# Two transformer blocks on one core: the adaLN modulation by halves, with query latents between them

### What is the reference?

```python
def rmsnorm(x, g):
    xf = x.astype(jnp.float32)
    y = xf * lax.rsqrt(jnp.mean(xf * xf, axis=-1, keepdims=True) + NORM_EPS)
    return (y * g.astype(jnp.float32)).astype(x.dtype)

def adaln(cond, w_mod, b_mod):
    return jnp.split(jax.nn.silu(cond) @ w_mod + b_mod, 6, axis=-1)

def modulate(h, shift, scale):
    return h * (1 + scale) + shift
...
        sh1, sc1, g1, sh2, sc2, g2 = [m[:, None, :] for m in adaln(c, w_mod[l], b_mod[l])]
        csh1, csc1, cg1, csh2, csc2, cg2 = adaln(c_ctx, w_mod[l], b_mod[l])
        hx = modulate(rmsnorm(x, norm_attn_g[l]), sh1, sc1)
        hc = modulate(rmsnorm(ctx, norm_attn_g[l]), csh1, csc1)
        kn_c, kr_c, v_c, nk_c, nv_c = mixer_keys_values(hc @ w_in[l][:, Q_COLS:], kv_a_norm_g[l], w_ukv[l])
        proj = hx @ w_in[l]     # columns: 384 query latents (ql), 512 naq, 256+32 kvl and rope keys, 512 nak, 512 nav
        q_m, nq = mixer_queries(proj[..., :Q_COLS], q_a_norm_g[l], w_uq[l])   # rmsnorm(ql) @ w_uq
```

### Which lines change?

The first four `w_mod` loads come in the order 0, 2, 1, 3, so that the first two hold shift and scale of feature tiles 0 to 3 and the other two those of 4 to 7. Two loads now share one PSUM bank (the second writes the rows shifted by two), are copied once and picked by one set of four products. The query weights are loaded in two halves of 0.75 MB by feature tiles: the first ahead of `w_mod`, the second behind its fourth load; the third `w_mod` load goes to a free part of `arena`. The latent products of feature tiles 0 to 3 (36 matmuls) run on TensorE between the second and the third `w_mod` load, those of 4 to 7 behind the fourth. The squares of the context are made on ScalarE, added over the 8 feature tiles on VectorE in three steps, and summed over partitions by one matmul instead of eight. Products with a zero operand (bf16, 512 columns) are put ahead of and behind the waits: 20 in all. `naq` goes ahead of `kvl`, and the context's norm behind the first products. Slots of the later loads move by one.

```diff
-L_QL, L_KVL, L_NAQ, L_NAK, L_NAV, L_UQ, L_UKV = range(4, 11)
+L_QL, L_MOD, L_NAQ, L_KVL, L_NAK, L_NAV, L_UQ, L_UKV = 0, 1, 5, 6, 7, 8, 9, 10
+MOD_ORDER = (0, 2, 1, 3)
...
-        return (3, 4, 5, 2,  3, 4, 5, 3, 4, 5, 3,  4, 5, 3, 4, 5, 3, 4, 5,  3, 4)[n]
+        return (3,  4, 5, 2, 4,  5, 3, 4, 5, 3, 4,  5, 3, 4, 5, 3, 4, 5, 3,  4, 5)[n]
...
-PROD = ([("ql", i, "AD"[i % 2]) for i in range(3)] + [("kvl", 0, "D"), ("kvl", 1, "A"), ("kr", 0, "D")]
-        + [("naq", i, "AD"[i % 2]) for i in range(4)]
+PROD = ([("ql", i, "AD"[i % 2]) for i in range(3)] + [("naq", i, "AD"[i % 2]) for i in range(4)]
+        + [("kvl", 0, "D"), ("kvl", 1, "A"), ("kr", 0, "D")]
...
+        def home(n):
+            return arena[:, 4096:8192] if n == L_MOD + 2 else ring[:, slot_of(n), :]
...
-            for n in range(4):
-                issue(n, w_mod[n])
+            def query_weights(half, done):
+                cols = slice(half * KD // 2 * QL, (half + 1) * KD // 2 * QL)
+                sp.dma_start(home(L_QL)[:, cols], w_in_part("ql")[0][:, cols]).then_inc(done, 16)
+
+            query_weights(0, ql_landed)
+            issue(L_MOD, w_mod[MOD_ORDER[0]])
+            issue(L_MOD + 1, w_mod[MOD_ORDER[1]])
             sp.dma_start(ctxT, ctxT_d).then_inc(in_ctx, 16)
-            issue(L_QL, *w_in_part("ql"))
+            issue(L_MOD + 2, w_mod[MOD_ORDER[2]])
+            issue(L_MOD + 3, w_mod[MOD_ORDER[3]])
+            query_weights(1, landed[slot_of(L_QL)])
+            issue(L_NAQ, *w_in_part("naq"))
             issue(L_KVL, *w_in_part("kvl"))
             sp.dma_start(con[:, CON_FIRST:NCON], con_d[:, CON_FIRST:NCON]).then_inc(in_rest, 16)
-            issue(L_NAQ, *w_in_part("naq"))
             sp.dma_start(row[:, :], row_d.broadcast_to([P, NROW])).then_inc(in_row, 16)
             sp.dma_start(wr[:, :, :], wr_d).then_inc(in_row, 16)
             issue(L_NAK, *w_in_part("nak"))
...
-            nc.scalar.activation(hT[:, :, 0:T], xT[:, :, :], ACT.Square).then_inc(squares[0], 1)
+            nc.scalar.activation(hT[:, :, 0:T], xT[:, :, :], ACT.Square).then_inc(x_sq, 1)
+            def queries_to_hi(half):
+                act.wait_ge((ql_landed, landed[slot_of(L_QL)])[half], 16)
+                ks = slice(4 * half, 4 * half + 4)
+                for c in range(3):
+                    nc.scalar.activation(chunk_part(w_hi, CHUNK1, c)[:, ks, :], chunk_src(CHUNK1, c)[:, ks, :], ACT.Copy
+                                         ).then_inc((ql_hi, chunk_hi[0])[half], 1)
+
+            queries_to_hi(0)
             act.wait_ge(var, NORM_STEP[0] + 1)
             nc.scalar.activation(rstd[:, 0:T], rstd[:, 0:T], ACT.Sqrt).then_inc(std, 1)
...
+            def mod_copy(half):
+                act.wait_ge(mod_streamed, 2 * half + 2)
+                nc.scalar.activation(modp[:, half * 512:(half + 1) * 512], bank[4 + half], ACT.Copy).then_inc(mod_copied, 1)
+
+            def shift(s, ks):
+                for k in ks:
                     act.wait_ge(normed, NORMED[0] + KD * s + k + 1)
                     nc.scalar.activation(hT_hi[:, k, s * T:(s + 1) * T], hT[:, k, s * T:(s + 1) * T], ACT.Identity,
                                          bias=mod[:, k, s:s + 1]).then_inc(shifted, 1)
+
+            mod_copy(0)
+            shift(0, range(4))
+            act.wait_ge(in_ctx, 16)
+            nc.scalar.activation(hT[:, :, T:2 * T], ctxT, ACT.Square).then_inc(ctx_sq, 1)
+            act.wait_ge(var, NORM_STEP[0] + 2)
+            nc.scalar.activation(rstd[:, T:2 * T], rstd[:, T:2 * T], ACT.Sqrt).then_inc(std, 1)
+            mod_copy(1)
+            queries_to_hi(1)
+            shift(0, range(4, KD))
+            chunk_to_hi(0, CHUNK1, 3)
...
+                if n == 3:
+                    shift(1, range(KD))
...
-            pe.wait_ge(silu_c, 1)
-            def square_sum(part):
-
-                pe.wait_ge(squares[0], part + 1)
-                at = slice(part * T, (part + 1) * T)
-                for k in range(KD):
-                    last = nc.tensor.matmul(bank[7][:, at], ones, hT[:, k, at], start=(k == 0), stop=(k == KD - 1))
-                last.then_inc(sumsq, 1)
-
-            for half in range(4):
-                mod_stream(half, half)
-                if half == 0:
-                    pe.wait_ge(in_con, 16)
-                    square_sum(0)
-                else:
-                    mod_pick(half - 1)
-            mod_pick(3)
-            square_sum(1)
...
+            def latent_q(half):
+
+                for part, x in ((w_hi, hT_hi), (w_lo, hT_hi), (w_hi, hT_lo)):
+                    for c in range(3):
+                        if x is hT_hi:
+                            done = (ql_hi, chunk_hi[0])[half] if part is w_hi else (ql_lo, chunk_lo[0])[half]
+                            pe.wait_ge(done, c + 1)
+                        for k in range(4 * half, 4 * half + 4):
+                            if part is w_hi and c == 0:
+                                pe.wait_ge(shifted if x is hT_hi else shifted_lo, k + 1)
+                            last = nc.tensor.matmul(bank[c][:, 0:T], chunk_part(part, CHUNK1, c)[:, k, :], x[:, k, 0:T],
+                                                    start=(part is w_hi and x is hT_hi and k == 0),
+                                                    stop=(x is hT_lo and k == KD - 1))
+                        if x is hT_lo and half == 1:
+                            last.then_inc(prod_ready, 1)
+
+            zero = cs[:, 0, 47:48].bitcast(mybir.dt.bfloat16)[:, 0:1]
+
+            def clear(b):
+                return nc.tensor.matmul(bank[b][:, :], zero.broadcast_to([P, P]), zero.broadcast_to([P, 512]),
+                                        start=True, stop=False, skip_group_check=True)
+
+            def stay_awake(n, b):
+                for _ in range(n):
+                    clear(b)
+
+            pe.wait_ge(silu_c, 1)
+            pe.wait_ge(in_con, 16)
+            pe.wait_ge(x_sq, 1)
+            for k in range(KD):
+                last = nc.tensor.matmul(bank[7][:, 0:T], ones, hT[:, k, 0:T], start=(k == 0), stop=(k == KD - 1))
+            last.then_inc(sumsq, 1)
+            mod_stream(L_MOD, 4, 0, True, False)
+            mod_stream(L_MOD + 1, 4, 2, False, True)
+            stay_awake(3, 3)
+            mod_pick(0)
+            stay_awake(5, 3)
+            latent_q(0)
+            mod_stream(L_MOD + 2, 5, 0, True, False)
+            pe.wait_ge(ctx_added, 3)
+            nc.tensor.matmul(bank[7][:, T:2 * T], ones, hT[:, 0, T:2 * T], start=True, stop=True).then_inc(sumsq, 1)
+            stay_awake(4, 3)
+            mod_stream(L_MOD + 3, 5, 2, False, True)
+            stay_awake(3, 3)
+            mod_pick(1)
+            stay_awake(5, 3)
+            latent_q(1)
...
-            dve.wait_ge(sumsq, SUMMED[0] + 1)
-            V.tensor_scalar(rstd[:, 0:T], bank[7][:, 0:T], 1.0 / D, EPS, ALU.mult, ALU.add).then_inc(var, 1)
-            dve.wait_ge(std, NORM_STEP[0] + 1)
-            link(V.reciprocal(rstd[:, 0:T], rstd[:, 0:T]))
-            dve.wait_ge(in_ctx, 16)
-            V.tensor_tensor(hT[:, :, T:2 * T], ctxT, ctxT, ALU.mult).then_inc(squares[0], 1)
-            dve.wait_ge(mod_picked, 4)
-            dve.wait_ge(in_vec, 16)
-            link(V.tensor_tensor(mod[:, 0:16, :], bank[6][:, 0:32].rearrange("p (n c) -> p n c", c=2),
-                                 bc(v_("b_mod", 0, 16), 2, [P, 16, 2]), ALU.add))
-            link(V.scalar_tensor_tensor(A1[:, :, :], mod[:, 8:16, :], 1.0, bc(v_("g_attn", 0, 8), 2, [P, 8, 2]),
-                                        ALU.add, ALU.mult))
-            for s in range(2):
-                if s == 1:
-                    dve.wait_ge(sumsq, SUMMED[0] + 2)
-                    V.tensor_scalar(rstd[:, T:2 * T], bank[7][:, T:2 * T], 1.0 / D, EPS, ALU.mult, ALU.add
-                                    ).then_inc(var, 1)
-                    chunk_to_lo(0, CHUNK1, 3)
-                    dve.wait_ge(std, NORM_STEP[0] + 2)
-                    link(V.reciprocal(rstd[:, T:2 * T], rstd[:, T:2 * T]))
-                for k in range(KD):
-                    src = (xT, ctxT)[s][:, k, :]
-                    V.scalar_tensor_tensor(hT[:, k, s * T:(s + 1) * T], src, A1[:, k, s:s + 1],
+            def queries_to_lo(half, cs_=range(3)):
+                ks = slice(4 * half, 4 * half + 4)
+                for c in cs_:
+                    dve.wait_ge((ql_hi, chunk_hi[0])[half], c + 1)
+                    low_part(chunk_part(w_lo, CHUNK1, c)[:, ks, :], chunk_src(CHUNK1, c)[:, ks, :],
+                             chunk_part(w_hi, CHUNK1, c)[:, ks, :]).then_inc((ql_lo, chunk_lo[0])[half], 1)
+
+            def first_rstd(s):
+                at = slice(s * T, (s + 1) * T)
+                dve.wait_ge(sumsq, SUMMED[0] + s + 1)
+                V.tensor_scalar(rstd[:, at], bank[7][:, at], 1.0 / D, EPS, ALU.mult, ALU.add).then_inc(var, 1)
+                dve.wait_ge(std, NORM_STEP[0] + s + 1)
```

(127 more changed lines are left out.)

16 lines of the change are left out of this document (3 added, 13 removed).

### What does the profiler show before the change?

How to read it: one execution, slowest core, us unless ns; L and a number is a source line. 1 busy time by engine, 2 the same in 40 slices (tenths; PEclk the granted TensorE clock), 3 DMA queues, 4 the chain that set the end, 5 groups by cost and what they waited for, 6 DMA issues and landing times.

```text
span 825.6 us, 12042 instructions
## 1 busy us (share of the span) xinstructions
PE 783.1 (95%) x4708; PEld 561.0 (68%) x4708; DVE 396.3 (48%) x710; ACT 309.1 (37%) x564; POOL 21.5 (3%) x22
## 2 busy tenths in 40 slices
PE   4899999998998999999999998998799999999997
PEld 2588885444794544553555357886698999999885
DVE  0685504578744111110111136766546888888543
ACT  2443203555624101110110035644344666666443
POOL 0000020022000000000000000010000000000000
PEclk9899999999999999999999998999898999999999
DMA  9925022976359999999999993205200545576301
GB/s 380 416 116 211 15 87 102 350 283 248 114 211 383 393 420 422 422 422 422 422 422 423 420 431 134 104 0 205 102 27 17 202 191 203 197 291 237 141 1 51
DMA packets 22549, 198.89 MB, mean 241 GB/s; under 512 B 2512, under 2 KB 2896, under 8 KB 3952
## 3 DMA queue, kind: packets, MB, share of 16 engines
q1 hardware_dynamic: 21600, 194.80, 58.9%
q0 software_dynamic: 624, 3.28, 1.0%
q10 hardware_dynamic: 288, 0.30, 0.1%
HBM read 197.31 MB, written 1.05 MB: 240 GB/s over the span
## 4 chain that ended last, share of the span: by engine, by line
PE 83%; DVE 7%; ACT 5%; DMA 3%; issue 1%; DVEq 0%; SPq 0%; ACTq 0%
PE banks L1400 13%; PE banks L1040 8%; PE banks L1656 7%; PE banks L1426 7%; PE banks L1631 5%; PE banks L1639 5%; PE banks L1635 5%; PE banks L1365 4%; PE banks L1376 3%; DVE w_lo L1705 3%; PE banks L1188 2%; PE banks L981 2%; ACT w_hi L622 2%; DMA ring<-in_w_in 2%; PE banks L1197 2%; PE banks L1066 2%
## 5 line engine op out<-in xcount | busy, mean ns | idle before, releaser
L1705 DVE TENSOR_TENSOR w_lo<-ring,w_hi 128x1024 fp32r<-128x1024 f32 x119 | 144.9, 1224 | 93.4 <-ACT w_hi L622 47.1
L1400 PE MATMUL banks<-ring,att 128*64 128x512 f32 x512 | 111.3, 592 | 1.9 <-DVE att L2013 1.9
L1400 PEld LDWEIGHTS banks<-ring,att 128*64 128x64 f32 x512 | 36.8, 137 | 74.4 <-issue 74.4
L622 ACT ACTIVATE w_hi<-ring 128x1024 fp32r<-128x1024 f32 x53 | 54.9, 1053 | 41.5 <-PE banks L1040 28.9
L1426 PE MATMUL banks<-ring,att 128*64 128x512 f32 x256 | 56.7, 595 | 0.6 <-DVE att L2030 0.6
L2028 DVE TENSOR_TENSOR att<-att,banks 128x512 f32<-128x512 f32 x8 | 5.5, 688 | 98.7 <-PE banks L1400 98.7
L1631 PE MATMUL banks<-h_hi,w_hi 128*128 128x256 f32 x352 | 51.4, 286 | 0.3 <-ACT h_hi L916 0.3
L893 ACT ACTIVATE w_hi<-ring 128x1024 fp32r<-128x1024 f32 x44 | 46.2, 1052 | 13.2 <-PE banks L1639 13.2
L1639 PE MATMUL banks<-h_lo,w_hi 128*128 128x256 f32 x352 | 49.7, 284 | 0.0
L1635 PE MATMUL banks<-h_hi,w_lo 128*128 128x256 f32 x352 | 49.4, 283 | 0.0
L1631 PEld LDWEIGHTS banks<-h_hi,w_hi 128*128 128x128 f32 x352 | 46.0, 192 | 1.8 <-ACT h_hi L916 1.0
(11 more groups left out here) (341 smaller groups left out, 1383.1 us busy)
## 6 DMA issues: line engine op xcount, KB each, us to landing
ring<-in_w_down SPq DMA_DIRECT2D x33, 1024.0 KB, 11.4
ring<-in_w_gate SPq DMA_DIRECT2D x32, 1024.0 KB, 12.0
ring<-in_w_up SPq DMA_DIRECT2D x32, 1024.0 KB, 15.2
ring<-in_w_mod SPq DMA_DIRECT2D x12, 2048.0 KB, 9.3
ring<-in_w_up SPq DMA_DIRECT2D x11, 2048.0 KB, 7.7
ring<-in_w_in SPq DMA_DIRECT2D x8, 2048.0 KB, 13.2
ring<-in_w_down SPq DMA_DIRECT2D x5, 2048.0 KB, 10.8
ring<-in_w_out SPq DMA_DIRECT2D x4, 2048.0 KB, 7.9
```

Source lines behind the costliest of these rows:

```text
L622: nc.scalar.activation(chunk_part(w_hi, chunk, c), chunk_src(chunk, c), ACT.Copy).then_inc(chunk_hi[stage], 1)
L1400: last = nc.tensor.matmul(bank[2 + j][CAP * e:CAP * (e + 1), :], xs[:, k, CAP * e:CAP * (e + 1)], slot(n + e, KD)[:, k, :], start=(k == 0) ...
L1705: return V.tensor_tensor(dst, src, high.bitcast(F32), ALU.subtract)
```

### What were the times without the change?

| what | value |
|---|---|
| median time of 3 runs | 824.59 us |
| profiled execution, its own time | 827.35 us |
| its span in the trace | 825.6 us |
| TensorE busy (span) | 783.1 us (95%) |
| VectorE, ScalarE busy | 396.3 us (48%), 309.1 us (37%) |
| TensorE busy in 0 to 20, 20 to 30, 30 to 40 us | 8.19, 8.88, 8.31 us |
| TensorE busy in each 10 us from 40 to 110 us | 10.00 us |
| granted clock in 20 to 30, 30 to 40, 40 to 50, 50 to 60 us | 0.83, 1.00, 0.83, 1.00 |
| DMA, 0 to 20, 20 to 30, 30 to 40 us | 379, 417, 424 GB/s |
| constants `con` (first part), issue to landing | 10.6 us |
| `w_mod` loads: the first, waited for until | 11.8 us |

### What was expected?

Loads bound the start up to 37 us, query weights landing last at 33.51 us, then TensorE. The next projection, about 5 us earlier than at 49.10 us, should carry nearly whole to 819.5 us, range 814.5 to 824.5 us.

### What happened to the run time?

Change in run time: -0.41%.

The changed kernel took 823.62 us, the kernel before 827.27 us (medians of 20 runs each); the ratio is 0.9959, 95% interval 0.9943 to 0.9974, which is 3.4 us of 827.27. On two other chips the same kernel came to 0.9975 (0.9953 to 0.9998) and 0.9978 (0.9955 to 1.0002). The kernel before had a median of 824.59 us in the 3 runs that the prediction could see. Two single executions far above all others, of 893.13 us and 4396.68 us, are left out of the ratios.

The account below looks back on a forecast made before the run.

Parts of the forecast that it names:

- TensorE's head start would be about 5 us: Start of the kernel: second half of latents ends about 44 us, so the next projection starts about 5 us before 49.10 us.
- the gain is the overlap: Query latents at the start: 36 of the 72 matmuls run between the loads instead of all behind the last query weights.
- the zero products add about as much as they fill: TensorE at the start: zero products add about the time of the context's eight matmuls, where it would mostly wait.
- The fear that a falling clock takes the gain: Waits between latent halves: clock falls, streams take 3.43 us, products half speed; costs 8 us; no chance of its own.
- The 828 us named for it: Whole kernel: time forecast if the clock falls between the halves, costing 8 us instead of giving 5.
- what TensorE finishes early reaches the end nearly whole: Projections to kernel end: TensorE is gapless through the projections from 37 us, so the lead of about 5 us nearly all arrives.
- TensorE's 83% of the chain: Whole span: TensorE carries 83% of the chain and DMA 3%, given as the ground for the lead reaching the end.
- the carry from the projections to the end: Behind the projections: the lead of about 5 us should reach the kernel's end nearly whole.
- within 1% as held likeliest: Whole kernel: chance 0.75 for within 1%, 0.2 for faster by over 1%, 0.05 for slower by over 1%.

### Why the gain came, and why it was smaller than forecast

**The main cause of the outcome** is a lead at the start that is partly given back by a side effect of the change. The next projection, the first product behind the query latents, starts at 42.7 us in place of 47.8 to 49.1 us, about 5 us earlier. A table of constants that became two columns wider slows two GpSimd additions in the first attention from 3.8 to 4.5 us and the VectorE work beside them. That costs about 1.5 to 2 us: TensorE's wait for that work is 1.6 to 1.9 us longer, and runs compared at the same mean granted clock are 1.3 us (changed kernel) and 1.6 us (kernel before) slower with the wider table. With the old table and all else of the change the kernel was at 0.9938 and 0.9946 of the kernel before (4.5 to 5.1 us less), with the wider one at 0.9959, 0.9975 and 0.9978 (1.8 to 3.4 us less).

**That TensorE's head start would be about 5 us: right, but by luck in its parts.** The forecast had the first half of the latents ending near 30.5 us, the fourth stream near 35.5 us and the second half starting at 38.3 us; the trace has 28.8, 34.0 and 37.5 us. The second half took 5.2 us for a forecast of 5.5. It came to 42.7 us instead of 44, set against a kernel before whose start in another trace was 47.8 instead of 49.1 us.

**That the gain is the overlap: half right.** With both halves of the latents behind the fourth stream, and all else of the change kept, the next projection started at 45.0 us. The overlap is worth 2.3 us. Another 2.8 us come from starting at 36.2 us with half of the operands ready: 1.0 us from the earlier start, and 1.8 us as the 72 matmuls take 8.8 us and not the 10.6 us that they took in the kernel before where its clock was up.

**That the zero products add about as much as they fill: missed.** The forecast gave them no worth of their own. Without them TensorE stood idle for 1.7 us ahead of each half, the granted clock fell to 0.79 to 0.87 in stretches where it had been 1.00, the next projection started 2.7 us later and the whole gain was gone (826.63 us, kernel before 824.23 us, changed kernel on the same chip 822.98 us). In the kernel before, 20 such products in its own waits changed nothing that can be measured (ratio 0.9993). The fear that a falling clock takes the gain was the right one, and these products are what kept it away. Its price was not: the streams kept their 1.92 us and the start lost 2.7 us and not 8. The 828 us named for it also does not follow from 8 us lost, which would be 832.6 us by the base of 824.59 us. The Trainium skill's page "TensorE: Matmul & The Clock Gate", section "HAM oscillation — how this bites in real kernels", describes bursts of matmuls that start at the lower clock behind each wait for a load. The trace without the products agrees in kind, with 1.70 us of idle time ahead of each slow half, though its waits are for other engines and shorter than the ones described there.

**That what TensorE finishes early reaches the end nearly whole: this step failed.** It was argued from TensorE's 83% of the chain, and it took everything behind the projections for unchanged. The instructions are unchanged, but one of their operands moved. The scaling of the probabilities on VectorE is on TensorE's path, and TensorE waited 4.5 us for it in place of 2.6 us in two of three traces of the changed kernel; in the third, where the first addition came later, it waited 2.7 us. Moving the constants back brought the additions to 3.8 and 4.1 us and the wait to 2.9 us; moving them in the kernel before, with no other edit, brought its additions to 4.5 and 4.6 us and the wait to 4.5 us. The Trainium skill, page "SBUF — State Buffer", section "SBUF: two separate sides", says that VectorE in some modes and GpSimd hold a shared port pair exclusively for a whole instruction. The trace agrees: two scalings that take 0.88 us alone last 5.11 us beside an addition of 4.53 us and end 0.68 us behind it. Why eight bytes make the addition slower was not tried and stays open.

**The size.** The forecast of 819.5 us was made against a median of 824.59 us from three runs, 5.1 us less. Over 20 runs the kernel before came to 827.27 us and the changed kernel to 823.62 us. The time lies in the range of 814.5 to 824.5 us, and within 1% as held likeliest, but the gain is 3.65 us and not 5.1. The term that was mis-sized is the carry from the projections to the end: nearly all of 5.1 us was forecast, and some 1.5 to 2 us less arrived. That leaves 3.1 to 3.6 us, as the 20 runs show; the 1.8 and 2.1 us on the two other chips are less, but their intervals reach 3.9 us. With the old table the gain is 4.5 and 5.1 us, as forecast, but with intervals from 2.3 to 7.4 us and at a mean clock 0.002 to 0.003 above that of the kernel before; how much of that is the zero products at the start and how much chance is not shown. The profiled pair hides this, since its 7.6 us hold luck of the clock: over the 20 runs of the changed kernel the time rises by 0.6 us with each 0.001 that the mean clock falls (a straight line fitted through them), and this one had 0.988 where the mean of them all is 0.983.

### What carries over to other kernels?

Where a weight is loaded in parts, work that needs the first part can run while the rest comes, but look also at what the later products find ready: here an earlier start with more operands ready brought as much as the overlap. Fill short waits of TensorE ahead of a dense stretch if its clock is seen to fall there, and only there. When a change widens a table of constants, compare the durations of every instruction that reads it, on all engines, and not only those of the stage that was edited; a new constant can often be read out of one that is there.

### What did the runs show that was not expected?

GpSimd's addition of 128x2048 floats with a mask broadcast from the table takes 3.80 us (4.08 and 4.11 us in two of eight cases) with the mask at column 542 and 4.51 to 4.72 us at column 544; its two smaller additions of 128x1024 go from 2.00 to 2.41 us with the same shift. VectorE's scaling of two 128x512 tiles takes 0.88 us alone and up to 5.25 us beside such an addition. Eight bytes in a table thus cost 1.5 to 2 us, most of what the overlap had brought (2.3 us).
